# Second mixer's heads: sum of squares in two rounded products, another order of the next head's start and of the weight halves

**Profiler page.** The page is one execution under the profiler, slowest core; times in us unless marked ns, Lnnn a source line. Parts: engine busy times, 40 slices in busy tenths (PEclk is TensorE's granted clock), DMA queues, the critical chain, the costliest instruction groups (busy, mean ns, idle before and its releaser), DMA issues.

```text
span 2282.2 us, 31346 instructions
## 1 busy us (share of the span) xinstructions
PE 2233.9 (98%) x12303; PEld 1824.5 (80%) x12303; DVE 928.5 (41%) x1521; ACT 878.1 (38%) x1253; POOL 1220.8 (53%) x1058
## 2 busy tenths in 40 slices
PE   8999999999999999999999999999999999999998
PEld 6777777788888777777778888877888889889897
DVE  5556554611111632666551111157554236414233
ACT  4343343624224454555362423435333224222223
POOL 3665666645454465888765444445313245555555
PEclk9999999999999999999999999999999999999999
DMA  5222212232222222211232233222311113333232
GB/s 158 74 63 86 74 62 85 77 102 92 92 92 93 92 89 68 66 56 56 66 103 92 92 97 104 90 95 71 100 48 38 56 56 93 93 93 93 92 97 79
DMA packets 236567, 189.68 MB, mean 83 GB/s; under 512 B 9295, under 2 KB 225804, under 8 KB 236316
## 3 DMA queue, kind: packets, MB, share of 16 engines
q1 hardware_dynamic: 234190, 183.78, 26.2%
q10 hardware_dynamic: 2254, 4.18, 0.6%
HBM read 185.83 MB, written 2.10 MB: 82 GB/s over the span
## 4 chain that ended last, share of the span: by engine, by line
PE 88%; POOL 4%; DVE 3%; ACT 3%; issue 2%; DMA 0%; SPq 0%; DVEq 0%; ACTq 0%; POOLq 0%
PE ps L2908 44%; PE ps L3181 12%; PE ps L1470 8%; PE ps L679 4%; PE ps L3047 3%; PE ps L2950 3%; PE ps L2960 2%; POOL hdd L460 2%; POOL hdd L458 2%; PE ps L1821 1%; PE ps L1571 1%; POOL w_lo L1976 1%; PE ps L747 1%; PE ps L3314 1%; DVE xc L2593 1%
## 5 line engine op out<-in xcount | busy, mean ns | idle before, releaser
L1976 POOL TENSOR_TENSOR w_lo<-raw,w_hi 128x512 fp32r<-128x512 f32 (+2 forms) x756 | 909.5, 1236 | 907.6 <-ACT w_hi L2154 891.2
L2154 ACT ACTIVATE w_hi<-raw 128x2048 fp32r<-128x2048 f32 (+2 forms) x187 | 324.7, 1737 | 525.4 <-PE ps L2908 348.6
L2908 PE MATMUL ps<-b_hi,w_hi 128*128 128x512 f32 (+1 forms) x1080 | 360.9, 360 | 2.0 <-POOL w_lo L1976 2.0
L2908 PE MATMUL ps<-b_hi,w_lo 128*128 128x512 f32 (+1 forms) x1080 | 361.8, 360 | 0.0
L2908 PE MATMUL ps<-b_lo,w_hi 128*128 128x512 f32 (+1 forms) x1080 | 360.3, 359 | 0.0
L2908 PEld LDWEIGHTS ps<-b_hi,w_hi 128*128 128x128 f32 x1080 | 193.0, 188 | 36.8 <-POOL w_lo L1976 2.5
L2908 PEld LDWEIGHTS ps<-b_hi,w_lo 128*128 128x128 f32 x1080 | 191.7, 188 | 32.3 <-issue 0.5
L2908 PEld LDWEIGHTS ps<-b_lo,w_hi 128*128 128x128 f32 x1080 | 192.0, 188 | 31.6
L2908 PE MATMUL ps<-a_hi,w_lo 128*128 128x512 f32 x512 | 202.5, 396 | 0.0
L2908 PE MATMUL ps<-a_lo,w_hi 128*128 128x512 f32 x512 | 201.3, 393 | 0.0
L2908 PE MATMUL ps<-a_hi,w_hi 128*128 128x512 f32 x512 | 201.1, 393 | 0.0
(11 more groups left out here) (436 smaller groups left out, 4295.6 us busy)
## 6 DMA issues: line engine op xcount, KB each, us to landing
raw<-in_mlp_w_dram SPq DMA_DIRECT2D x128, 512.0 KB, 4.3
raw<-in_w_up_dram SPq DMA_DIRECT2D x44, 512.0 KB, 5.0
raw<-in_ssd_w_in_dram SPq DMA_DIRECT2D x40, 512.0 KB, 4.8
raw<-in_hgrn_w_in_dram SPq DMA_DIRECT2D x48, 256.0 KB, 3.2
raw<-in_w_in_dram SPq DMA_DIRECT2D x24, 512.0 KB, 5.2
raw<-in_w_down_dram SPq DMA_DIRECT2D x20, 512.0 KB, 3.9
raw<-in_ssd_w_out_dram SPq DMA_DIRECT2D x16, 512.0 KB, 4.2
raw<-in_ple_w_gate_dram SPq DMA_DIRECT2D x12, 512.0 KB, 4.0
```

The source lines that it names most:

```text
L1976: last = nc.gpsimd.tensor_tensor(w_lo[:, slot, piece], raw[:, slot, i * q:(i + 1) * q], w_hi[:, slot, piece].bitcast(F32), ALU.subtract)
L2154: nc.scalar.activation(w_hi[:, slot, at:at + n], raw[:, slot, 0:n], ACT.Copy).then_inc(whi_ready, 1)
L2908: last = nc.tensor.matmul(ps[:, b + s, 0:nn], w[:, k, m * P:(m + 1) * P], v[:, k, c0 + s * nn:c0 + (s + 1) * nn], start=(k == 0 and first) ...
```

**Old kernel.**

| what | value |
|---|---|
| time, median of 3 | 2284.87 us (2283.62 to 2288.29) |
| profiled execution, its time | 2283.97 us |
| its span | 2282.2 us |
| granted TensorE clock, mean | 0.998 |
| TensorE busy over the span | 2233.9 us, 98% |
| GpSimd busy over the span | 1220.8 us, 53% |
| ScalarE, one weight half (`w_hi`, 128x1024) | 1.05 us |
| ScalarE, Ln of the sum and Exp of it (L562, L564) | 0.69 and 0.60 us |
| ScalarE, one of three exponentials for `hkd` (L531) | 0.39 us |
| GpSimd's wait for `hk` at a head's first product (L458) | 9.9 us in 7 |
| GpSimd's wait for `w_hi` in the mixer's stretch | 21.4 us in 8 |

**Computes.**

```python
def hgrn2_mixer(u, w_in, lb, norm_w, w_out):
    q, fz, v, g = jnp.split(u @ w_in, 4, axis=-1)
    log_f = jnp.logaddexp(jnp.log(lb), jnp.log1p(-lb) + jax.nn.log_sigmoid(fz))
    k = (1.0 - lb) * jax.nn.sigmoid(-fz)
...
    def step(s_prev, inp):
        q_, kk, v_, b_ = inp
        diff = b_[:, :, None] - b_[:, None, :]
        dec = jnp.exp(jnp.where(mask, diff, -jnp.inf))
        scores = jnp.einsum('blhk,bshk,blshk->bhls', q_, kk, dec)
        o = jnp.einsum('bhls,bshv->blhv', scores, v_) + jnp.einsum('blhk,bhkv->blhv', q_ * jnp.exp(b_), s_prev)
...
    o = rms_norm(o, norm_w).reshape(bsz, seq, D_MODEL) * jax.nn.silu(g.astype(jnp.float32))
    return o.astype(u.dtype) @ w_out
```

**Modification.** The squares, formerly one fp32 tile, are written twice: in full (`hkd`) and rounded (`hs_hi`); VectorE subtracts the two (`hs_lo`), and two rounded matmuls with rounded ones sum them. ScalarE runs `begin(h + 1)` right after the squares, ahead of the third weight half and of the norm; within it `level(h, 1)` goes last. The copy of the normed outputs goes behind level 3 of the next head. `level(h, 5)` goes ahead of a weight half and a copy. VectorE makes levels 2 and 3 of the next head ahead of the norm. GpSimd cuts its third weight half behind the products of level 4 of the next head, and the low part of the normed outputs behind level 5. TensorE fills 18 slices ahead of the first head (16 before), and 5 and 1 around the sum (3 and 3 before).

```diff
@@ GpSimd
                     if i == 0:
-                        pool.wait_ge(k_ready, h + 1)
+                        pool.wait_ge(free_act, FA_HGRN + 2 * h + 1)
                     d = hdd[:, i % 4]
                     nc.gpsimd.tensor_tensor(halves_of(d, m, True), halves_of(d, m, True),
                                             halves_of(hq[:], m, True), ALU.mult).then_inc(w_ready, 1)
+                    if i == 0:
+                        pool.wait_ge(k_ready, h + 1)
...
-                    if i == 4 and h == 0:
-                        unit(4)
-                    if i == 4 and h:
+                    if i == 4:
+                        if h == 7:
+                            out_lo(6)
+                        unit(3 * h + 4)
+                    if i == 5 and 0 < h < 7:
                         out_lo(h - 1)
                 unit(3 * h + 5)
                 unit(3 * h + 6)
-                if h < 7:
-                    unit(3 * h + 7)
@@ ScalarE
             def begin(h):
                 level(h, 0)
-                level(h, 1)
...
                 nc.scalar.activation(hk[:], hlk[:], ACT.Exp, scale=-1.0).then_inc(k_ready, 1)
-
+                level(h, 1)
+
+            def normed(h):
+
+                act.wait_ge(on_ready, h * 2 + 2)
+                own.did(nc.scalar.activation(carried[:, 7:8], ho[:, 0:1], ACT.Copy))
+                nc.scalar.activation(a_hi[:, h, 0:T], ho[:], ACT.Copy).then_inc(bhi_ready, 1)
+                b_at.add()
...
                 level(h, 2)
                 level(h, 3)
-                if h == 0:
+                if h:
+                    normed(h - 1)
+                else:
                     unit(4)
...
                 level(h, 4)
+                level(h, 5)
                 unit(3 * h + 5)
                 act.wait_ge(vt_done, h + 1)
...
-                level(h, 5)
                 level(h, 6)
...
                 nc.scalar.activation(hkd[:], bank[6], ACT.Square).then_inc(osq_ready, 1)
+                nc.scalar.activation(hs_hi[:], bank[6], ACT.Square).then_inc(osq_ready, 1)
                 if h < 7:
+                    begin(h + 1)
                     unit(3 * h + 7)
                 act.wait_ge(ovar_done, h + 1)
...
-                if h < 7:
-                    begin(h + 1)
-                act.wait_ge(on_ready, h * 2 + 2)
...
+            normed(7)
@@ VectorE
             for h in range(8):
-                level(h, 2)
-                level(h, 3)
...
+                dve.wait_ge(osq_ready, 2 * h + 3)
+                nc.vector.tensor_tensor(hs_lo[:], hkd[:], hs_hi[:].bitcast(F32), ALU.subtract).then_inc(osq_low, 1)
+                if h < 7:
+                    level(h + 1, 2)
+                    level(h + 1, 3)
                 dve.wait_ge(orstd_ready, h + 1)
@@ TensorE
-            fill(16)
+            fill(18)
...
                 pe.wait_ge(kd_ready, h + 1)
+                if h:
+                    pe.wait_ge(on_ready, 2 * h - 1)
...
-                fill(3)
-                pe.wait_ge(osq_ready, h + 1)
-                nc.tensor.matmul(bank[4], ones, hkd[:], start=True, stop=True).then_inc(ovar_done, 1)
-                fill(3)
+                fill(5)
+                pe.wait_ge(osq_ready, 2 * h + 3)
+                nc.tensor.matmul(bank[4], ones_r[:], hs_hi[:], start=True, stop=False)
+                pe.wait_ge(osq_low, h + 1)
+                nc.tensor.matmul(bank[4], ones_r[:], hs_lo[:], start=False, stop=True).then_inc(ovar_done, 1)
+                fill(1)
```

More of the change, by code:

```diff
@@ L49 @@
 FD_HGRN = BASE + GROUPS * 14 + BLOCKS * 8 + 8
+FA_HGRN = FA_PLE[0] + 8 + 8
 FD_PROJ = FD_HGRN + 8 + 8 + BLOCKS * 8 + 8 + 24
@@ L331, in two_blocks @@
         level_masks = sb("level_masks", [P, len(LEVELS) * P], F32, hg)
+        hs_hi = sb("hs_hi", [P, T], F32R, hg)
+        hs_lo = sb("hs_lo", [P, T], F32R, hg)
+        ones_r = sb("ones_r", [P, P], F32R, hg)
         masks = [level_masks[:, i * P:(i + 1) * P] for i in range(len(LEVELS))] + [ident]
@@ L420, in two_blocks @@
         NS = NL + 1
-        sc_clear = sem("sc_clear")
+        osq_low = sem("osq_low")
         def sq_slot(k):
@@ L524, in begin @@
                 nc.scalar.activation(hk[:], hlk[:], ACT.Exp, scale=-1.0).then_inc(k_ready, 1)
+                level(h, 1)
[4 more added lines that the diff above has]
+                b_at.add()
+            nc.scalar.activation(ones_r[:], ones, ACT.Copy).then_inc(osq_ready, 1)
             forget(0)
@@ L564, in hgrn_act @@
                 nc.scalar.activation(bank[5], hqe[:], ACT.Exp, scale=-0.5).then_inc(orstd_ready, 1)
-                if h < 7:
-                    begin(h + 1)
-                act.wait_ge(on_ready, h * 2 + 2)
-                own.did(nc.scalar.activation(carried[:, 7:8], ho[:, 0:1], ACT.Copy))
-                nc.scalar.activation(a_hi[:, h, 0:T], ho[:], ACT.Copy).then_inc(bhi_ready, 1)
-                b_at.add()
+            normed(7)
             fa.add(16)
@@ L584, in hgrn_dve @@
             dve.wait_ge(alo_ready, ALO[3] + KD)
-            nc.vector.memset(hsc[:], 0.0).then_inc(sc_clear, 1)
+            own.did(nc.vector.memset(hsc[:], 0.0))
             def forget(n):
@@ L629, in hgrn_dve @@
             level(0, 1)
-            dve.wait_ge(sc_clear, 1)
+            own.wait()
+            level(0, 2)
+            level(0, 3)
             for h in range(8):
-                level(h, 2)
-                level(h, 3)
                 for i in range(NS):
@@ L671, in hgrn_pe @@
             fa0, blo0, wlo0 = fa(), b_at(), chunk(3)
+            assert fa0 == FA_HGRN, (fa0, FA_HGRN)
             def tile_slice(n, k, b, hi, lo):
```

**After the run.** About level: a run takes 0.14% more time than it did.

Side by side the changed kernel took 2288.51 us (median of 20 runs, 2285.37 to 2293.27) and the kernel before 2285.22 us (20 runs, 2283.62 to 2290.05). The ratio is 1.0014 with a 95% interval of 1.0008 to 1.0020: slower by 3.3 us, between 1.8 and 4.6.

The account below looks back on a forecast made before the run. TensorE was taken to bound the kernel, only just. Its saving of 0.4 us a head stood against a longer loop through ScalarE and GpSimd: 28.2 us a head, about 3.5 us more over seven handovers, so 2288 us, range 2278 to 2295.

Parts of the forecast that it names:

- within 0.2%: Whole kernel: the case that the time stays within 0.2% of the kernel before; chance 0.35.
- slower: Whole kernel: the case that the changed kernel is slower; chance 0.38, against 0.27 for faster.
- The mechanism in the heads: Loop of outputs, ScalarE, GpSimd's products, level 6's score: grows despite TensorE's shorter work; 28.2 us a head, 0.5 us more.
- the seven handovers: From one head to the next: 0.5 us more a head, about 3.5 us more over all seven.
- The saving of the two rounded products: Sum of squares on TensorE: 0.87 us becomes about 0.46 us, 0.4 us a head less, 3.3 us in all.
- The early start: GpSimd's products start about 3.5 us after the outputs, 3 us earlier; its weight half takes that back for levels 5 and 6.
- The new wait for `hkd`: GpSimd after levels 0 and 1: done at about 6.7 us, exponentials land at about 8.0 us, a new wait of 1.3 us.
- when level 6 is ready: GpSimd's level 6 products end at about 23.2 us instead of 21.8, leaving nothing of its score's 0.6 us in hand.
- nearly as full as TensorE: Premise about GpSimd in this stage: TensorE bounds the kernel only just, since GpSimd is almost as busy.

**Why the prediction was right in its time, and only partly in its sum.**

2288 us were predicted and 2288.5 measured, slower by 3.3 us, 0.14%; "within 0.2%" had been given 0.35, a little less than "slower" with 0.38. The mechanism in the heads came out as forecast. That the time did too is in good part luck: the forecast put all 3.5 us into the seven handovers from one head to the next, which together became 0.2 us longer, and the measured loss comes from the end of the mixer, which the forecast left out, and from a lower granted clock.

Names used below: a head's scores are built in seven levels, 0 to 6, each of them multiplied by GpSimd before TensorE can use it; `hkd` are three exponentials of ScalarE that GpSimd needs between levels 1 and 2; a filler is a slice of another head's projection that TensorE does between its steps.

- **Main cause: TensorE's saving of 0.41 us a head turns into waiting for GpSimd, and the end of the mixer becomes 1.8 us longer.** In the heads TensorE was busy 188.5 us instead of 191.6 and idle 7.6 instead of 4.2, so that they took 196.0 us from the first head's first score to the last one's, 195.8 before.
- **What it waits for is one unbroken row of work:** a weight half, Ln, Exp and the exponentials for `hkd` on ScalarE, then GpSimd from `hkd` to level 6, which now holds the third weight half (2.79 us). Level 6 was ready 22.4 us after the previous head's outputs, 21.7 before, and TensorE's wait rose from 0.3 to 1.0 us in a middle head. With that weight half put back at the end of the head on ScalarE and GpSimd the heads took 193.0 us and the whole kernel 2285.2 us, 0.9995 of the kernel before (0.9986 to 1.0004). With ScalarE's part of it alone moved behind the exponentials for `hkd` the heads took 193.3 us and the whole kernel 2285.1 us. No run moved GpSimd's part alone; that it stands on the path is read from the chain of waits.
- **The saving of the two rounded products was sized rightly (0.87 us against 0.46 us, two matmuls of 0.23 us), and didn't arrive.** With one fp32 product put back the kernel took 2287.6 us and TensorE waited 6.3 instead of 9.2 us for products. Work taken from an engine that waits for another became waiting here.
- **The early start was right:** GpSimd's products started 3.5 us after the outputs, as worked out, and the weight half in the middle gave that back.
- **The new wait for `hkd` was foreseen but sized too large:** 1.3 us predicted, 0.58 measured. The exponentials ended 7.5 us after the outputs instead of 8.0, and GpSimd reached them later, since its products of level 1 took 0.88 us each and not 0.69.
- **The term that was mis-sized is when level 6 is ready:** 23.2 us after the outputs were predicted, 22.4 measured, so 0.7 us later than before and not 1.4. Its score had about 0.6 us in hand, and what is left is what the middle heads show: a handover took 27.87 us instead of 27.72, 0.15 more, where 0.5 more were predicted. The first handover became 0.65 us shorter, and so the seven together only 0.2 us longer, not 3.5. GpSimd was also less full than the premise "nearly as full as TensorE" says: in the kernel before it was busy 165 of the 196 us of the heads, TensorE 192.
- **The term that was left out is the tail.** The changed kernel fills two slices more before the first head and five instead of three before the sum of squares. Two slices fewer are then left behind the last head's outputs (9 instead of 11, of 0.70 us each), and its norm starts 1.0 us later, so that TensorE waits 2.2 us for the last low part where it didn't wait before. The last head also waits 1.6 us at level 5, since GpSimd cuts a weight half there too. Against 1.7 us less work these waits make the 1.8 us. With two slices of the last head moved behind its outputs, and the sum one slice sooner, the wait at the end went and the mixer was 1.2 us shorter.
- **A second thing left out is the clock.** At the same granted clock the changed kernel was 1 to 2 us slower, not 3.3 (2288.1 against 2286.4 us in runs granted 0.997); in the mean it was granted 0.9964, the kernel before 0.9974. Whether the change lowers the clock or only met it isn't shown.

Not settled: how much of the row's delay is GpSimd's weight half and how much ScalarE's, and why the clock was lower. That the waits of heads and tail add up to the mixer's 2.3 us is known from single traces; the intervals of the times are wider than the parts.

**What to carry to other kernels.**

When two engines hand work to each other in a loop, draw the loop that goes through both, from one head's outputs to the next, and add up what stands on it; a saving counts only if it lies there. A piece of work that fills an idle stretch at the start of a loop isn't free further down: ask which consumer comes behind it and how much that consumer has in hand (here 0.6 us against a piece of 2.8). Fillers taken early are missing at the end, so look at what they covered behind the last turn of the loop. And with differences of a tenth of a per cent, compare runs of the same granted clock before looking for a cause in the program.

**What was not expected of the hardware.**

VectorE's scans became slower in the changed kernel, with the same shapes. The scans of both kernels, before first (ns least/median/most), and the changed kernel's scans and GpSimd's weight halves of one head:

```profile
L599 DVE TENSOR_TENSOR_SCAN hb<-consts,hlf x32: 393/400/422, 897.9 to 1092.7; 128x128 f32<-128x128 f32 x32
```

```profile
L612 DVE TENSOR_TENSOR_SCAN hb<-consts,hlf x32: 390/394/1652, 898.3 to 1094.7; 128x128 f32<-128x128 f32 x32
```

```profile
1036.72 2.58 DVE L612 TENSOR_TENSOR_SCAN hb<-consts,hlf 128x128 f32<-128x128 f32 x4
1032.49 5.58 POOL L1999 TENSOR_TENSOR w_lo<-raw,w_hi 128x256 fp32r<-128x256 f32 x8
```

Four scans took 2.58 us where they took 1.36 before; the longest single one took 1.65 us. They now begin while GpSimd still cuts weight halves (until 1038.07); before, they began at 1036.36, when GpSimd's last was ending (1036.46). That made the first level's differences 1.2 us later and left ScalarE idle for 0.44 us ahead of them. These scans stand on the chain of waits of the changed kernel, 8.4% between 1000 and 1060 us, and no run took them out of it by themselves. The Trainium skill, page "SBUF — State Buffer", section "SBUF: two separate sides", says that VectorE with two SBUF inputs and GpSimd share a pair of ports as an exclusive lock, which whoever starts first holds for the whole instruction. The trace agrees in kind, but a scan waited for more than one instruction: the slow one began at 1036.72, 0.06 us behind a GpSimd subtraction, and ended at 1038.36, 0.28 us behind the end of the next subtraction (1038.08). With the third weight half put back, only one subtraction was left when the scan began, and the same scan took 0.90 us (1034.44 to 1035.34), again ending 0.28 us behind it.
